# Gathering the experts' down matrices straight from f32 rows, and rewriting only gate and up to bf16

### What does this kernel compute?

```python
def hybrid_mixer(xn, w_in, conv_qk, ...):
    proj = jnp.einsum('bsd,de->bse', xn, w_in)
    ...                                   # mLSTM heads and gMLP groups, both causal in time
    return jnp.einsum('bse,ed->bsd', y, w_out)

def hierarchical_moe(xn, ..., w_gate, w_up, w_down):
    ...                                   # top 2 of 32 experts per token, blocks of 128 rows of one expert
    def expert_block(args):
        xblk, e = args
        hid = jax.nn.silu(xblk @ w_gate[e]) * (xblk @ w_up[e])
        return hid @ w_down[e]
    ...

def reference(x, ...):
    h = x                                 # (4, 8192, 1024) f32
    h = h + hybrid_mixer(rms_norm(h, norm1_g), ...)
    h = h + hierarchical_moe(rms_norm(h, norm2_g), ...)
    return rms_norm(h, final_g)
```

### Which lines change?

The f32 weights come as two arrays, gate and up (8192 columns a row) and down (4096 columns a row). Only the first is rewritten to bf16, still in 128 pieces of 32 rows, two in each of the 64 steps. In the experts' stage the weight buffer becomes two: gate and up are gathered from the bf16 rows, and down is gathered from the f32 rows into a bf16 tile, the DMA converting on its way. Each has its own semaphores; the gather of gate and up waits for the `up` product of the block that last used the buffer, that of down for its `down` product.

```diff
-    wcat = din("wcat", [NE * 128, 12288])
+    w_gu = din("w_gu", [NE * 128, 8192])
+    w_dn = din("w_dn", [NE * 128, 4096])
...
-    wcat_bf = nc.dram_tensor("wcat_bf", [NE * 128, 12288], BF16)
+    wgu_bf = nc.dram_tensor("wgu_bf", [NE * 128, 8192], BF16)
...
             def convert(n):
                 e.wait_ge(s[f"wconv{n % 4}"], 16 * (n // 4))
-                e.dma_start(out=wcat_bf.ap()[n * 32:(n + 1) * 32, :], in_=wcat.ap()[n * 32:(n + 1) * 32, :]).then_inc(s[f"wconv{n % 4}"], 16)
+                e.dma_start(out=wgu_bf.ap()[n * 32:(n + 1) * 32, :], in_=w_gu.ap()[n * 32:(n + 1) * 32, :]).then_inc(s[f"wconv{n % 4}"], 16)
...
                 if T < NTA:
-                    for _ in range(3 if is_main(T) else 1):
+                    for _ in range(2):
                         convert(n)
...
-        wbuf = [sb([128, 12288], BF16, f"wbuf{i}", stW) for i in range(NSTR)]
+        wgu = [sb([128, 8192], BF16, f"wgu{i}", stW) for i in range(NSTR)]
+        wdn = [sb([128, 4096], BF16, f"wdn{i}", stW) for i in range(NSTR)]
...
             def load_w(t):
                 b = block_of(t)
+                e.wait_ge(s["Up_pe"], max(0, t - NSTR + 1))
+                e.wait_ge(s[f"ld_w{t % NSTR}"], 16 * (t // NSTR))
+                e.indirect_dma_start(out=wgu[t % NSTR][:], out_offset=None, in_=wgu_bf.ap(), in_offset=bass.IndirectOffsetOnAxis(ap=woff_i[:, b:b + 1], axis=0),
+                                     bounds_check=wbnd, oob_is_err=False).then_inc(ld_w(t)[0], 16)
                 e.wait_ge(s["Y_pe"], max(0, 2 * (t - NSTR + 1)))
-                e.wait_ge(s[f"ld_w{t % NSTR}"], 16 * (t // NSTR))
-                e.indirect_dma_start(out=wbuf[t % NSTR][:], out_offset=None, in_=wcat_bf.ap(), in_offset=bass.IndirectOffsetOnAxis(ap=woff_i[:, b:b + 1], axis=0),
-                                     bounds_check=wbnd, oob_is_err=False).then_inc(ld_w(t)[0], 16)
+                e.wait_ge(s[f"ld_d{t % NSTR}"], 16 * (t // NSTR))
+                e.indirect_dma_start(out=wdn[t % NSTR][:], out_offset=None, in_=w_dn.ap(), in_offset=bass.IndirectOffsetOnAxis(ap=woff_i[:, b:b + 1], axis=0),
+                                     bounds_check=wbnd, oob_is_err=False).then_inc(ld_d(t)[0], 16)
...
             def down(t):
-                wb = wbuf[t % NSTR]
+                wb = wdn[t % NSTR]
+                e.wait_ge(*ld_d(t))
                 e.wait_ge(s["hidT"], t + 1)
```

More of the change, by code:

```diff
@@ L32 @@
 gb_pe gocol gt gu gv h1 h1_st0 h1_st1 h1_st2 hT_pe h_rs h_sq halo hid hidT idsT_pe kcast kt_pe ktm ld_const ld_fg ld_g1 ld_h0 ld_h1 ld_hp
-ld_hx ld_ids ld_r0 ld_r1 ld_r2 ld_s0 ld_s1 ld_w0 ld_w1 ld_w2 ld_w3 ld_wsp ld_x0 ld_x1 ld_x2 ld_xs0 ld_xs1 ld_xs2 ld_xs3 ld_xs4 ld_xs5 ld_y0
+ld_hx ld_ids ld_r0 ld_r1 ld_r2 ld_s0 ld_s1 ld_d0 ld_d1 ld_d2 ld_d3 ld_w0 ld_w1 ld_w2 ld_w3 ld_wsp ld_x0 ld_x1 ld_x2 ld_xs0 ld_xs1 ld_xs2 ld_xs3 ld_xs4 ld_xs5 ld_y0
 ld_y1 ld_y2 ld_y3 ld_y4 ld_y5 ld_y6 ld_y7 lg m_e nqa og out_st0 out_st1 out_st2 out_st3 plan plan_row plan_w plan_x q_halo q_pe q_tap qh_pe
@@ L1293, in ld_w, with ld_d @@
             return s[f"ld_w{t % NSTR}"], 16 * (t // NSTR + 1)
+        def ld_d(t):
+            return s[f"ld_d{t % NSTR}"], 16 * (t // NSTR + 1)
         def ld_xs(t):
@@ L1416, in gate @@
                 w = t % 2
-                wb = wbuf[t % NSTR]
+                wb = wgu[t % NSTR]
                 e.wait_ge(s["xsT"], t + 1)
@@ L1447, in down @@
                     for fc in range(4):
-                        ins = e.matmul(out=pf[4 + hf][:], lhsT=hidT[t % 2][:, fc * 128:(fc + 1) * 128], rhs=wb[:, 8192 + fc * 1024 + hf * 512:8192 + fc * 1024 + (hf + 1) * 512], start=(fc == 0), stop=(fc == 3))
+                        ins = e.matmul(out=pf[4 + hf][:], lhsT=hidT[t % 2][:, fc * 128:(fc + 1) * 128], rhs=wb[:, fc * 1024 + hf * 512:fc * 1024 + (hf + 1) * 512], start=(fc == 0), stop=(fc == 3))
                     ins.then_inc(s["Y_pe"], 1)
@@ L1608, in build, with rows_gu, rows_dn @@
     return nc
-def make_wcat(w_gate, w_up, w_down):
+def rows_gu(w_gate, w_up):
     g = w_gate.reshape(NE, 8, 128, 512).transpose(0, 2, 1, 3)
     u = w_up.reshape(NE, 8, 128, 512).transpose(0, 2, 1, 3)
-    gu = np.concatenate([g, u], axis=3).reshape(NE, 128, 8192)
-    dn = w_down.reshape(NE, 4, 128, 1024).transpose(0, 2, 1, 3).reshape(NE, 128, 4096)
-    return np.ascontiguousarray(np.concatenate([gu, dn], axis=2).reshape(NE * 128, 12288))
+    return np.ascontiguousarray(np.concatenate([g, u], axis=3).reshape(NE * 128, 8192))
+def rows_dn(w_down):
+    return np.ascontiguousarray(w_down.reshape(NE, 4, 128, 1024).transpose(0, 2, 1, 3).reshape(NE * 128, 4096))
 def kernel(**inputs):
@@ L1628 @@
         "b_router": np.concatenate([f("b_router_group")[0], f("b_router_expert")[0]]),
-        "wcat": make_wcat(f("w_gate")[0], f("w_up")[0], f("w_down")[0]), "final_g": f("final_g"),
+        "w_gu": rows_gu(f("w_gate")[0], f("w_up")[0]), "w_dn": rows_dn(f("w_down")[0]), "final_g": f("final_g"),
     }
```

### Where does the old version spend its time?

The page is one execution under the profiler, slowest core; times in us unless marked ns, Lnnn a source line. Parts: engine busy times, 40 slices in busy tenths (PEclk is TensorE's granted clock), DMA queues, the critical chain, the costliest instruction groups (busy, mean ns, idle before and its releaser), DMA issues. The chain is left out here.

```text
span 2491.1 us, 36552 instructions; the slowest of 8 cores (2439.7 to 2491.1 us)
## 1 busy us (share of the span) xinstructions
PE 1538.7 (62%) x9878; PEld 777.1 (31%) x9878; DVE 1122.9 (45%) x2610; ACT 913.5 (37%) x1562; POOL 685.0 (27%) x921
## 2 busy tenths in 40 slices
PE   1677667788774675676664420678888879886000
PEld 0333333344342332333332210234344434442000
DVE  1566656677674564556553331122222222222666
ACT  4465645565554353344333220122222323232211
POOL 1011111132331221323131312234334443442333
PEclk9787878899887787878787765789899999998555
DMA  7388986899999999999999983885878664665997
GB/s 186 72 153 159 178 167 141 145 149 157 173 139 90 157 92 144 104 102 119 101 126 97 133 76 115 278 285 186 282 227 291 189 229 135 231 240 182 320 319 246
DMA packets 100900, 430.57 MB, mean 173 GB/s; under 512 B 34428, under 2 KB 35477, under 8 KB 92256
## 3 DMA queue, kind: packets, MB, share of 16 engines
q0 software_dynamic: 47792, 283.01, 57.8%
q1 hardware_dynamic: 43696, 120.06, 18.2%
q10 hardware_dynamic: 9216, 25.17, 6.7%
HBM read 644.66 MB, written 192.97 MB: 336 GB/s over the span
## 5 line engine op out<-in xcount | busy, mean ns | idle before, releaser
L1423 PE MATMUL pf<-wbuf,xsT 128*128 128x512 bf16 x760 | 200.9, 412 | 118.7 <-DMA wbuf<-wcat_bf,woff_i 70.4
L960 DVE SCALAR_TENSOR_TENSOR cacc<-pre,cw,cacc 128x512 f32<-128x512 f32 x288 | 216.5, 752 | 21.5 <-DVE cacc L960 0.8
L1351 POOL DMA_INDIRECT wbuf<-wcat_bf,woff_i x95 | 96.1, 1012 | 379.4 <-PE pf L1448 262.4
L1474 ACT COPY xsT<-ptr 128x1024 bf16<-128x1024 bf16 x95 | 96.2, 1012 | 268.1 <-PE ptr L1412 179.4
L426 PE MATMUL pf<-xT,wqk 128*128 128x512 bf16 x768 | 191.2, 394 | 2.7 <-issue 1.9
L1431 PE MATMUL pf<-wbuf,xsT 128*128 128x512 bf16 x760 | 186.8, 390 | 0.0
L1448 PE MATMUL pf<-wbuf,hidT 128*128 128x512 bf16 x760 | 179.5, 379 | 1.3 <-DVE hidT L1562 1.3
L490 PE MATMUL pf<-wvo,xT 128*128 128x512 bf16 x512 | 167.2, 486 | 0.1
L704 ACT COPY pre<-pf 128x512 f32<-128x512 f32 x96 | 56.0, 583 | 290.1 <-PE pf L426 272.9
L1562 DVE COPY hidT<-ptr 128x512 bf16<-128x512 bf16 x95 | 40.4, 425 | 269.3 <-PE ptr L1438 245.8
L1469 ACT ACTIVATE eg<-pf 128x512 f32<-128x512 f32 x95 | 56.7, 597 | 274.5 <-PE pf L1423 251.4
(11 more groups left out here) (260 smaller groups left out, 3236.6 us busy)
## 6 DMA issues: line engine op xcount, KB each, us to landing
wcat_bf<-wcat POOLq DMA_DIRECT2D x128, 768.0 KB
yc<-ytok SPq DMA_DIRECT2D x64, 512.0 KB, 19.4
xb<-x_pre SPq DMA_DIRECT2D x32, 512.0 KB, 8.2
xb<-x_main SPq DMA_DIRECT2D x32, 512.0 KB, 21.2
h1b<-x_main SPq DMA_DIRECT2D x32, 512.0 KB
h1buf<-h1b ACTq DMA_DIRECT2D x32, 512.0 KB, 30.7
hp<-h1buf SPq DMA_DIRECT2D x24, 512.0 KB, 13.6
out<-hp POOLq DMA_DIRECT2D x24, 512.0 KB, 8.9
```

Source lines behind the costliest of these rows:

```text
L960: e.scalar_tensor_tensor(out=ca[:], in0=p[:, t:t + 512], scalar=cw[:, t, ch:ch + 1], in1=ca[:], op0=ALU.mult, op1=ALU.add).then_inc(s["con ...
L1351: e.indirect_dma_start(out=wbuf[t % NSTR][:], out_offset=None, in_=wcat_bf.ap(), in_offset=bass.IndirectOffsetOnAxis(ap=woff_i[:, b:b + 1] ...
L1423: ins = e.matmul(out=pf[w][:], lhsT=xsT[w][:, kc, :], rhs=wb[:, kc * 1024:kc * 1024 + 512], start=(kc == 0), stop=(kc == 7))
L1474: e.copy(out=xsT[t % 2][:].rearrange("p c t -> p (c t)"), in_=ptr[0][:]).then_inc(s["xsT"], 1)
```

### How fast was the old version?

| | |
|---|---|
| time, median of 3 runs | 2518.97 us (2510.18 to 2561.62) |
| profiled execution | 2492.62 us, span 2491.1 us on its slowest core |
| busy over the span | PE 62%, DVE 45%, ACT 37%, POOL 27% |
| pieces rewritten | issued from 105.5 to 1432.3 us |
| early steps, 150 to 400 us | DMA engines' busy share 0.78 to 0.96 in stretches of 50 us |
| `h1buf` stores, one a main step | 32, issued from 500.9 to 1464.3 us, so 31.1 us a step |
| 500 to 700 us | 24 pieces issued, DMA share 0.96 and 0.99 |
| 700 to 1480 us | DMA share 0.98 to 1.01; VectorE waits 164.9 us in 12 waits for stores of `xn2t`, GpSimd 63.9 us for rewritten pieces |
| experts' stage, 1560 to 2300 us | software queue 162.26 MB, 67.1% of the engines; DMA share 0.63 to 0.74 from 1600 to 2250 us |
| indirect DMA on GpSimd | about 1 us each |

### Did it help?

New time over old: 0.9841, so faster.

The changed kernel took 2496.97 us (median of 19 runs, 2462.04 to 2555.69), the kernel before 2516.56 us in the same 19 rounds. The ratio is 0.9841, 95% interval 0.9805 to 0.9877: about 40 us faster, under half of the 84 us forecast.

A forecast was written before the change was run, and what follows sets the result against it. The prediction took the second half of the mixer to be bound by DMA. Its terms, 2519 - 175 (main steps) + 30 (early steps) + 60 (experts' stage), gave about 2435 us, with a range of 2345 to 2525.

The forecast's parts named there:

- the experts' stage: Experts' stage: down gathers charged by f32 bytes, about 100 us more DMA over some 32 loads, about 60 us reaching the end.
- the main steps: Second half of the mixer: DMA leaves the path, a step falls from 31 to about 25.5 us, 175 us less.
- The early steps: First half of the mixer: two smaller pieces, 8.0 us a step against 6.0; about 1 us shows, 30 us more.
- The way to the other side: Experts' stage: converting gather takes 10 us a down matrix, 200 us undo the gain, about 2580 us; slower by over 2%: 0.15.
- faster by over 2%: Whole kernel: outcome given chance 0.62, against 0.23 for within 2% and 0.15 for slower by over 2%.

### Why the forecast had the right sign and twice the size

**The main cause.** Rewriting a third fewer bytes took most of the DMA off the path of the main steps: they fell from 30.9 to 26.4 us, 138 us in all, and the hand-over after them (from the last `h1buf` store to the first weight gather) by 15 us, together 153 us (means over eight cores). Most of it is the smaller piece: with three pieces of 512 KB a main step took 27.05 us on cores 0 to 3, with two 26.53, with three of 768 KB 31.2. Two prices took 116 of the 153 back. The early steps, which now rewrite two pieces of 512 KB instead of one of 768 KB, end 54 us later; the experts' stage, which now gathers the down matrices from f32 rows, is 61 us longer. With 2 us less at the end, the measured 40 us are left.

The forecast's terms came to 85 us. Of the 45 that were missing, 37 are in the main steps and 24 in the early steps, the two terms that failed; the hand-over, which the forecast did not have, gave 15 back by luck.

**The main steps: mechanism right, size too large; in microseconds the largest miss.** The forecast said that DMA would leave the path and a step would fall from 31 to 25.5 us, 175 us in all. The stores of normalised rows that VectorE had waited 164.9 us for on core 1 no longer hold it, and the software queue's share there fell from 67.7% to 29.7%. The step came to 26.4 us, and its 31 intervals to 138 us less, not 175. The forecast priced the two pieces left in a main step at nothing: its 25.5 us were the floor, for with no rewriting in the main steps at all a step took 25.4 us. Two pieces still cost about one microsecond.

**The early steps: mechanism right, passed on too little.** In proportion this term failed most: 54 us against 30. The DMA prices held. Two small pieces take 7.9 us of engine time a step where one large one took 6.0, and all DMA 11.2 us where it was 9.5. The forecast let half of the rise show, on engines that it read as nearly 90% busy. On core 1 the DMA rose by 1.7 us and the step by 1.6, from 10.9 to 12.5: all of it showed. The loads of x landed after 20.8 us instead of 8.6, and ScalarE's waits for them rose from 4.2 to 52.3 us in 250. So a busy share of 0.88 left no room for more here, though it cost next to nothing yet: with one small piece a step, at a share of 0.61, the first `h1buf` store came at 502.2 us on cores 0 to 3, against 504.0 before. Whether the engines' time or the late landing of the x loads sets the pace is not separated: no run gave these loads more buffers. With one small piece in each early step and three in each main step the early delay vanished, the main steps took half a microsecond longer, and the kernel took 34 us less than the changed one on the same chip (0.9705 against 0.9841 of before).

**The experts' stage: right, with some luck.** The forecast charged the gathers by f32 bytes read, 100 us of DMA time, and let 60 reach the end. Its own rate, 1.05 MB more at 275 GB/s, gives 3.8 us a load and 122 us for 32 loads, not the 3 and 100 that it wrote; and that 60 of them would show was set without a working. With the down tiles gathered from bf16 rows and all else kept, the software queue took 540 instead of 655 us of engine time on core 1, so gathering from f32 rows costs 115, and the stage 720 instead of 789 us; the kernel fell to 0.952 of before. The fourth indirect DMA of each block, the other thing that could have lengthened the stage, cost nothing that shows in the mean: that run kept it and its stage was no longer than the 728 us of the kernel before.

**The way to the other side.** The forecast's strongest rival was a converting gather of 10 us for a down matrix, which would have added 200 us to the stage; 61 us were added. The time of 2497 us lies in the forecast range; the chance given to faster by over 2% was too high, since the main steps were priced at their floor and the early steps at half.

### What carries over to other kernels?

Work taken from one stage's DMA queue and moved to others is priced in each: here 153 us were gained where the engines were full, and 116 were paid in an early stretch and in the experts' stage. Judge spare DMA time by when its transfers land and who waits for them, not by the busy share: an early stretch at 0.88 had no room for more, while in the main steps a third piece, which took the share from 0.68 to 0.91, cost half a microsecond a step. Here the moved piece cost 60 us where it went and gained 16 where it left. A gather that converts from f32 saves the rewriting but reads twice the bytes in the stage that waits for them.

### What was not expected of the hardware?

- A DMA busy share just under 0.9 was already the edge in the early steps: from 0.61 to 0.88 core 1 did nearly the same work in 250 us (1209 and 1188 matrix products), at 0.90 nearly a fifth less (976). Four pieces a step instead of two raised the share only from 0.90 to 0.94 on core 1 and lengthened the early steps by 8.8 us each, 4.4 us a piece.
- The price of rewriting in a main step rose gently until the engines were full: 25.4 us with none, 26.4 with two pieces of 512 KB, 27.05 on cores 0 to 3 with three, and 30.9 with three of 768 KB.
- About 14,000 more packets in the experts' stage (50,071 against 36,198, with bf16 down rows; 9,348 of the further ones are under 512 B) went with 36 us more of engine time on core 1 and, in the mean of the cores, with no longer stage. The two were not traced side by side.
- The granted clock was lower where TensorE was kept waiting: in the early steps, 150 to 400 us on core 1, a mean between its two levels of 0.66 with four pieces (TensorE busy 89 us), 0.78 with two (147 us) and 0.83 with one (177 us).
